# A hybrid decoder layer on eight cores: loading the query weights earlier and running the output projection in two halves of token tiles

## The chip, the cores and the metric

The kernel runs on the 8 cores of one Trainium2 chip. Every core runs the same program on its own part of the batch; no core waits for another. The time is device microseconds (us) of the slowest core, smaller is better. TensorE (PE) multiplies matrices, VectorE (DVE) and ScalarE (ACT) do elementwise work, GpSimd (POOL) and SyncE (SP) here only issue DMAs.

## The reference, cut to what matters

```python
proj = jnp.einsum('bld,de->ble', x, w_in)
gb, gc, h, z_c, q, k, v, z_a, gate_c, gate_a = jnp.split(proj, SPLIT_OFFSETS, axis=-1)
conv_out, conv_state = short_conv(gc * h, conv_prev, conv_w)
y_c = jax.nn.silu(z_c) * gb * conv_out
...
o, k_state, v_state = attend_fn(q, k, v)
y_a = jax.nn.silu(z_a) * o
merged = (jax.nn.sigmoid(gate_c) * jnp.einsum('blc,cd->bld', y_c, w_conv_out)
          + jax.nn.sigmoid(gate_a) * jnp.einsum('bla,ad->bld', y_a, w_attn_out))
out = jnp.einsum('bld,de->ble', merged, w_out)
y = layer_norm(ALPHA * x + out, ln_g, ln_b)
```

x has 2048 features. There are 8 prompts of 2048 tokens and 128 sample sequences of 8 tokens, so one core has one prompt (16 tiles of 128 tokens) and 16 samples (one more tile of 128 tokens). The change touches the first step (the projection to q) and the last two (the product with w_out, and the layer norm of ALPHA times x plus that product).

## The kernel before, in words

A core works on its 17 tiles in two blocks (`BLOCKS`, line 18): block 0 has 8 prompt tiles and the sample tile, so 9 tiles; block 1 has 8 prompt tiles. In a block the stages follow each other:

- **x to xT** (lines 346 to 362): each tile of x is loaded by POOL as bf16 into a pair of scratch slots (two pairs, used in turn, so two tiles can be under way), transposed by PE in two halves of 8 transposes, and copied into `xT` by ACT and DVE. `xT` lies in the same memory (`big1`) as `pre`, the output of the block before, so the first copy waits until all y of that block is stored (the list `G1`).
- **q, k and v** (lines 381 to 425), the **attention and the short convolution** (to line 700), the **gate z_a** (705 to 716), all from `xT` and the weights `wa`.
- **The gated merge** (719 to 741) with the weights `wb`, which fills `mT`.
- **The output projection and the layer norm** (743 to 804) with the weights `wc`, four column blocks of 512.

All weights go through `wring`, a ring of two slots. `wload` (line 321) makes POOL issue a load into the slots in turn; the load waits until PE has done with the slot's old content. The weights lie in memory as f32 and become bf16 on the way, so a `wa` or `wc` load reads 4 MB and writes 2 MB. POOL issues in program order, so a load that waits holds back all POOL loads behind it. The same is true of SP, which issues the f32 loads and all stores.

The output projection goes over the column blocks (`nb_`, line 778), and within each over all tiles of the block. For a tile and a column block, PE runs one group of 16 matmuls into a PSUM bank (there are 8 banks); SP loads the 128x512 piece `x32` of x, called residual piece here, into one of four scratch slots (256 KB); DVE adds the two into `pre` (line 790) and takes the statistics of the piece before (`ln_stats`). In the last column block a tile is complete: `ln_a` (line 754) finishes its statistics on DVE and normalizes it on ACT, and `ln_b` (line 768) multiplies and adds the learned rows on DVE, after which SP stores the tile of y (1 MB). In the program, `ln_a` of tile ti-2 and `ln_b` of tile ti-3 stand behind the group of tile ti; the last ones stand behind the loop.

```python
if nb_ == 3:
    ln_a(ti - 2)
    ln_b(ti - 3)
```

So SP has the store of a tile of y, which waits for `ln_b`, ahead of the load of the next residual piece.

Of the kernel before, what the change touches and what calls it, by code (L numbers as in the profile page):

```python
# [9 lines left out]
ALU = mybir.AluOpType  # L10
# [5 lines left out]
ALPHA = float(2.0 ** 0.25)  # L16
# [137 lines left out]
def _mm(out, lhsT, rhs, start, stop, tp=None):  # L154
    if tp is None:
        return lambda e: e.matmul(out, lhsT=lhsT, rhs=rhs, start=start, stop=stop)  # L156
    return lambda e: e.matmul(out, lhsT=lhsT, rhs=rhs, start=start, stop=stop, tile_position=tp)  # L157
# [14 lines left out]
def _stt(out, in0, scalar, in1, op0, op1):  # L172
    return lambda e: e.scalar_tensor_tensor(out=out, in0=in0, scalar=scalar, in1=in1, op0=op0, op1=op1)  # L173
# [14 lines left out]
def build_nc():  # L188
# [8 lines left out]
    x_d = din("x", [NTOK, D])  # L197
# [3 lines left out]
    wa_d = din("wa", [52, 128, 16 * 128])  # L201
    wb_d = din("wb", [16, 128, 48 * 128])
    wc_d = din("wc", [4, 128, 16 * 512])
# [16 lines left out]
    with ExitStack() as es:  # L220
        k = K(nc, es)
# [6 lines left out]
        wring = sb("wring", [128, 2, 8192], BF16)  # L228
# [21 lines left out]
        pre = big1[:, :].bitcast(F32).rearrange("p (t d) -> p t d", d=D)  # L250
        mT = big2[:, 0:16 * TMAX].rearrange("p (k t) -> p k t", k=16)
# [15 lines left out]
        def scr_f32(s0, nslots):  # L267
            return scr[:, s0:s0 + nslots, :].rearrange("p s e -> p (s e)").bitcast(F32)
# [6 lines left out]
        def ts(s0, n=1):  # L275
            return T_scr[s0:s0 + n]

        T_bank = [Trk(excl=True, bank_id=i) for i in range(8)]
        T_w = [Trk(), Trk()]
# [7 lines left out]
        T_m = [[Trk() for _ in range(3)] for _ in range(16)]  # L287
        T_pre = [[Trk() for _ in range(4)] for _ in range(9)]
# [3 lines left out]
        G1 = T_xT + sum(T_yc, []) + sum(T_ya, []) + sum(T_pre, [])  # L292
        G2 = sum(T_q, []) + sum(T_kT, []) + T_v + sum(T_m, [])

        def bank(b):
            return ps[:, b, :]

        def bankb(b):
# [17 lines left out]
             reads=[T_bank[b0]], writes=[T_const])  # L316
# [4 lines left out]
        def wload(src_ap, nelem, nb4=0):  # L321
            s = wdma_i[0] % 2
            wdma_i[0] += 1
            dst = wring[:, s, 0:nelem]
            if nb4:
                dst = dst.rearrange("p (b e) -> p b e", b=nb4)
            k.dma("pool", dst, src_ap, writes=[T_w[s]])
            return s
# [3 lines left out]
        try:  # L332
            for bi, (ptiles, has_s) in enumerate(BLOCKS if not os.environ.get("KSTOP") else BLOCKS[:1]):
                ntl = len(ptiles) + (1 if has_s else 0)
# [6 lines left out]
                def nt_of(ti):  # L341
                    return ti // 4

                k.dma("sp", mg[:, 0, :], mp_d[:, :], writes=[T_mg])
                k.dma("sp", mg[:, 1, :], mo_d[:, :], writes=[T_mg])
                for ti in range(ntl):
                    s = ti % 2
                    xb = scr_bf(2 * s, 2)
                    k.dma("pool", xb, x_d[rows[ti]:rows[ti] + 128, :], writes=ts(2 * s, 2))
                    for hf in range(2):  # L350
                        b = k.nb()
                        fns = [_tr(bankb(b)[:, j * 128:(j + 1) * 128], xb[:, (hf * 8 + j) * 128:(hf * 8 + j + 1) * 128], identb[:])
                               for j in range(8)]
                        k.group(fns, reads=ts(2 * s, 2) + [T_const], writes=[T_bank[b]], extra=consts_ready)
                        eng = "act" if hf == 0 else "dve"
                        src = bankb(b).rearrange("p (j t) -> p j t", j=8)
                        dst = xT[:, hf * 8:(hf + 1) * 8, ti * 128:(ti + 1) * 128]
                        wr = [T_xT[nt_of(ti)]] + (G1 if (ti == 0 and hf == 0) else [])
                        if eng == "act":
                            k.op("act", _act(dst, src, AF.Copy), reads=[T_bank[b]], writes=wr)  # L360
                        else:
                            k.op("dve", _cp(dst, src), reads=[T_bank[b]], writes=wr)
# [16 lines left out]
                    return k.op("dve", _cp(dst, src), reads=reads, writes=writes)  # L379

                for qh in range(2):
                    slot = wload(wa_d[qh * 4:(qh + 1) * 4].rearrange("b p e -> p b e"), 8192, 4)
                    for bq in range(4):
                        c = qh * 4 + bq
                        for nti in range(nnt):
                            b, o, n = proj_group(slot, bq, nti)
                            wr = [T_q[c][nti]] + (G2 if (qh == 0 and bq == 0 and nti == 0) else [])
                            evac_copy(qT[:, c, o:o + n], bank(b)[:, 0:n], [T_bank[b]], wr)
# [360 lines left out]
                def ln_stats(ti, cc):  # L749
                    st_ = stt_[:, ti * 48:ti * 48 + 24].rearrange("p (c s) -> p c s", c=4)  # L750
                    k.op("dve", lambda e_, o_=st_[:, cc, :], i_=pre[:, ti, cc * 512:(cc + 1) * 512]: e_.bn_stats(out=o_, in_=i_),  # L751
                         reads=[T_pre[ti][cc]] + ts(4, 1), writes=[T_lnst[ti][cc]])

                def ln_a(ti):
                    if ti < 0 or ti >= ntl:
                        return
                    st_ = stt_[:, ti * 48:ti * 48 + 24].rearrange("p (c s) -> p c s", c=4)
                    mv = stt_[:, ti * 48 + 32:ti * 48 + 34]
                    rs = stt_[:, ti * 48 + 40:ti * 48 + 42]
                    k.op("dve", lambda e_, o_=mv, i_=st_: e_.bn_aggr(out=o_, in_=i_), reads=T_lnst[ti] + ts(4, 1), writes=[T_lnmv[ti]])  # L760
                    k.op("act", _act(rs[:, 0:1], mv[:, 1:2], AF.Ln, bias=LN_EPS), reads=[T_lnmv[ti]] + ts(4, 1), writes=[T_lnmv[ti]])
                    k.op("act", _act(rs[:, 0:1], rs[:, 0:1], AF.Exp, scale=-0.5), reads=ts(4, 1), writes=[T_lnmv[ti]])
                    k.op("act", _act(rs[:, 1:2], mv[:, 0:1], AF.Identity, scale=rs[:, 0:1]), reads=ts(4, 1), writes=[T_lnmv[ti]])
                    k.op("act", lambda e_, o_=rs[:, 1:2]: e_.mul(o_, o_, -1.0), reads=ts(4, 1), writes=[T_lnmv[ti]])
                    k.op("act", _act(pre[:, ti, :], pre[:, ti, :], AF.Identity, scale=rs[:, 0:1], bias=rs[:, 1:2]),
                         reads=[T_lnmv[ti]], writes=T_pre[ti])

                def ln_b(ti):
                    if ti < 0 or ti >= ntl:
                        return  # L770
                    k.op("dve", _tt(pre[:, ti, :], pre[:, ti, :], gb[:, 0, :], ALU.mult), reads=[T_mg], writes=T_pre[ti])
                    k.op("dve", _tt(pre[:, ti, :], pre[:, ti, :], gb[:, 1, :], ALU.add), reads=[T_mg], writes=T_pre[ti])
                    k.dma("sp", y_d[rows[ti]:rows[ti] + 128, :], pre[:, ti, :], reads=T_pre[ti], final=True)
# [1 line left out]
                k.dma("sp", mg[:, 0, :], g_d[:, :], writes=[T_mg])  # L775
                k.dma("sp", mg[:, 1, :], b_d[:, :], writes=[T_mg])
                xl_i = [0]
                for nb_ in range(4):
                    slot = wload(wc_d[nb_], 8192)
                    wv = wring[:, slot, :].rearrange("p (k j) -> p k j", j=512)  # L780
                    for ti in range(ntl):
                        xs = xl_i[0] % 4
                        xl_i[0] += 1
                        x32 = scr_f32(xs, 1)
                        k.dma("sp", x32, x_d[rows[ti]:rows[ti] + 128, nb_ * 512:(nb_ + 1) * 512], writes=ts(xs, 1))
                        b = k.nb()
                        k.group([_mm(bank(b)[:, :], mT[:, kc, ti * 128:(ti + 1) * 128], wv[:, kc, :], kc == 0, kc == 15) for kc in range(16)],
                                reads=[T_w[slot]] + [T_m[e][nt_of(ti)] for e in range(16)], writes=[T_bank[b]])
                        wr = [T_pre[ti][nb_]] + (G1 if (nb_ == 0 and ti == 0) else [])
                        k.op("dve", _stt(pre[:, ti, nb_ * 512:(nb_ + 1) * 512], x32, ALPHA, bank(b)[:, :], ALU.mult, ALU.add),  # L790
                             reads=ts(xs, 1) + [T_bank[b]], writes=wr)
                        if pend_bn[0] is not None:
                            ln_stats(*pend_bn[0])
                        pend_bn[0] = (ti, nb_)
                        if nb_ == 3:
                            ln_a(ti - 2)
                            ln_b(ti - 3)
                ln_stats(*pend_bn[0])
                pend_bn[0] = None
                ln_a(ntl - 2)  # L800
                ln_b(ntl - 3)
                ln_a(ntl - 1)
                ln_b(ntl - 2)
                ln_b(ntl - 1)

            b = k.nb()
            fns = [_tr(bank(b)[0:34, c * 128:(c + 1) * 128], csall[:, c, :], identf[:]) for c in range(4)]
# [98 lines left out]
```

How the kernel before makes its waits and increments, by code:

```python
    def emit(self, eng):  # L59
        for waits, fn, inc in self.ops:
            for sem, val in waits:
                eng.wait_ge(sem, val)
            ins = fn(eng)
            if inc is not None:
                ins.then_inc(inc[0], inc[1])
```

## Time and profile before

| what | us |
|---|---|
| runs shown, unprofiled | 2193.76 and 2337.89, median 2265.82 |
| profiled execution, its own time | 2198.23 |
| its span on the slowest core (core 7) | 2196.7 |
| spans of all cores | 2177.5 to 2196.7 |

The profile is of one execution. The stretches of core 7 in it, in us from the start of the span: block 0 starts its q projection at 66 and its output projection at 1030; block 1 starts its q projection at 1263 and its output projection at 2022; the span ends at 2197. The granted TensorE clock is given as a share of the full 2.4 GHz; 0.50 is the lower level, 1.2 GHz.

### The profile page before, as it was taken

The numbers are of one execution on the slowest core, as the hardware profiler recorded it, in microseconds if no ns is written. First come the engines' busy times: TensorE is split into PE (matmuls) and PEld (weight loads), VectorE is DVE, ScalarE is ACT, GpSimd is POOL, SyncE is SP. The second block draws the span as 40 slices with busy tenths as digits, with TensorE's granted clock in tenths as the row PEclk, the third lists the DMA queues.
The fourth block names the chain that finished last, engine by engine and source line by source line (L and its number), as shares of the span: only waits on it lengthen the run. The fifth ranks groups of instructions, "written<-read, shape, count | busy, mean of one in ns | idle before, by whom it ended". The sixth has DMA issues, their size and how long they took to land.

```text
span 2196.7 us, 29119 instructions; the slowest of 8 cores (2177.5 to 2196.7 us)
## 1 busy us (share of the span) xinstructions
PE 1854.9 (84%) x11400; PEld 942.6 (43%) x11400; DVE 653.3 (30%) x1152; ACT 421.9 (19%) x703; POOL 56.3 (3%) x96
## 2 busy tenths in 40 slices
PE   3790588799999999999990299898999999999980
PEld 2360444445555555555440246344444444444430
DVE  1010245543322122122345302345342112212346
ACT  1020234341111111110012202333321111110012
POOL 1000100000000000000000000000000000000000
PEclk9995699899999999999995599999999999999995
DMA  7514622224324334335634944242453344345733
GB/s 140 95 20 97 98 48 39 39 61 94 61 47 86 59 62 84 58 65 98 152 99 118 214 70 82 39 77 41 76 105 69 65 80 86 62 83 111 149 100 132
DMA packets 41387, 184.53 MB, mean 84 GB/s; under 512 B 3746, under 2 KB 8354, under 8 KB 32740
## 3 DMA queue, kind: packets, MB, share of 16 engines
q0 software_dynamic: 26304, 132.68, 35.1%
q1 hardware_dynamic: 14948, 49.97, 7.5%
q8 instruction: 93, 1.52, 0.3%
q14 instruction: 42, 0.34, 0.1%
HBM read 296.83 MB, written 22.42 MB: 145 GB/s over the span
## 4 chain that ended last, share of the span: by engine, by line
PE 81%; DMA 8%; DVE 5%; issue 3%; ACT 2%; SPq 1%; DVEq 0%; ACTq 0%; POOL 0%; POOLq 0%
PE ps L156 79%; DMA scr<-x 5%; DVE big L169 3%; DMA wring<-wa 2%; ACT scr L165 1%; DMA big<-msnew 1%; PE ps L161 1%; DVE scr L169 1%; SPq L137 1%; ACT L165 1%; PE ps L157 1%; DVE scr L751 0%; DVE scr L181 0%; ACT big L165 0%; DMA scr<-sc 0%
## 5 line engine op out<-in xcount | busy, mean ns | idle before, releaser
L156 PE MATMUL ps<-big,wring 128*128 128x512 bf16 (+1 forms) x7840 | 1490.6, 352 | 74.2 <-DVE scr L169 50.5
L156 PEld LDWEIGHTS ps<-big,wring 128*128 128x128 bf16 x7840 | 704.9, 99 | 818.7 <-issue 110.6
L165 ACT ACTIVATE scr<-ps 128x512 f32<-128x512 f32 (+3 forms) x432 | 228.1, 551 | 978.2 <-PE ps L156 940.6
L169 DVE TENSOR_TENSOR scr<-scr,ps 128x512 f32<-128x512 f32 (+1 forms) x240 | 145.7, 607 | 655.6 <-PE ps L156 565.4
L156 PE MATMUL ps<-wring,big 128*128 128x512 bf16 (+1 forms) x1696 | 269.4, 322 | 0.0
L156 PEld LDWEIGHTS ps<-wring,big 128*128 128x128 bf16 x1696 | 140.5, 98 | 128.4
L161 PE MATMUL ps<-identb,scr 128*128 128x128 bf16 x440 | 46.1, 281 | 115.8 <-DMA scr<-x 100.9
L165 ACT ACT_TABLE_LOAD x59 | 75.7, 1283 | 316.0 <-DVE scr L760 203.3
L165 ACT ACTIVATE big<-ps 128x1024 bf16<-128x1024 bf16 (+5 forms) x91 | 62.5, 688 | 371.6 <-PE ps L156 173.0
L169 DVE TENSOR_TENSOR scr<-scr,mg 128x512 bf16<-128x512 f32 (+1 forms) x128 | 80.6, 671 | 132.5 <-ACT scr L165 131.7
L173 DVE SCALAR_TENSOR_TENSOR big<-scr,ps 128x512 f32<-128x512 f32 x68 | 46.6, 686 | 184.2 <-DMA scr<-x 98.4
L161 PEld LDWEIGHTS ps<-identb,scr 128*128 128x128 bf16 x440 | 39.5, 129 | 124.0 <-issue 120.4
L156 PE MATMUL ps<-big,scr 128*128 128x65 bf16 (+1 forms) x624 | 31.5, 192 | 69.5 <-DVE scr L169 55.4
L169 DVE TENSOR_TENSOR big<-big,mg 128x2048 f32<-128x2048 f32 x34 | 76.9, 2268 | 4.7 <-ACT scr L165 2.9
L169 DVE TENSOR_TENSOR big<-scr 128x512 bf16<-128x512 f32 (+1 forms) x120 | 73.5, 612 | 12.7 <-DVE scr L169 0.2
L181 DVE CAST big<-ps 128x512 bf16<-128x512 f32 (+3 forms) x30 | 18.4, 612 | 157.7 <-PE ps L156 128.2
L156 PEld LDWEIGHTS ps<-big,scr 128*128 128x128 bf16 (+1 forms) x624 | 28.0, 100 | 84.2 <-issue 71.8
L169 DVE TENSOR_TENSOR big<-scr,big 128x512 bf16<-128x512 f32 (+1 forms) x56 | 29.0, 521 | 101.4 <-ACT scr L165 99.8
L173 DVE SCALAR_TENSOR_TENSOR scr<-scr,cwt 128x512 f32<-128x512 f32 (+1 forms) x80 | 53.5, 668 | 4.3
L751 DVE BATCH_NORM_STATS2 scr<-big 128x6 f32<-128x512 f32 x68 | 46.7, 686 | 0.0
L137 POOL DMA_DIRECT2D wring<-wa x26 | 19.3, 744 | 778.6 <-PE ps L156 748.0
L169 DVE TENSOR_TENSOR scr<-ps,esink 128x4 f32<-128x4 f32 x68 | 10.9, 160 | 85.0 <-PE ps L156 82.9
(46 smaller groups left out, 269.9 us busy)
## 6 DMA issues: line engine op xcount, KB each, us to landing
wring<-wa POOLq DMA_DIRECT2D x26, 2048.0 KB, 16.1
wring<-wb POOLq DMA_DIRECT2D x32, 1536.0 KB, 12.0
scr<-x SPq DMA_DIRECT2D x68, 256.0 KB, 5.1
y<-big SPq DMA_DIRECT2D x17, 1024.0 KB, 4.7
wring<-wc POOLq DMA_DIRECT2D x8, 2048.0 KB, 16.8
scr<-x POOLq DMA_DIRECT2D x17, 512.0 KB, 7.3
mg<-mprev SPq DMA_DIRECT2D x2, 1024.0 KB, 6.9
mg<-mown SPq DMA_DIRECT2D x2, 1024.0 KB, 12.0
```

Source lines behind the costliest of these rows:

```text
L137: s.add(lambda e, o=out, n=in_: e.dma_start(out=o, in_=n), deps, (sem, 16))
L156: return lambda e: e.matmul(out, lhsT=lhsT, rhs=rhs, start=start, stop=stop)
L157: return lambda e: e.matmul(out, lhsT=lhsT, rhs=rhs, start=start, stop=stop, tile_position=tp)
L161: return lambda e: e.transpose(out, in_, ident)
L165: return lambda e: e.activation(out=out, in_=in_, func=func, bias=bias, scale=scale)
L169: return lambda e: e.tensor_tensor(out=out, in0=in0, in1=in1, op=op)
L173: return lambda e: e.scalar_tensor_tensor(out=out, in0=in0, scalar=scalar, in1=in1, op0=op0, op1=op1)
L181: return lambda e: e.tensor_copy(out=out, in_=in_)
L751: k.op("dve", lambda e_, o_=st_[:, cc, :], i_=pre[:, ti, cc * 512:(cc + 1) * 512]: e_.bn_stats(out=o_, in_=i_), reads=[T_pre[ti][cc]] + ts ...
```

## The change

Two edits, both in the order in which the program is written; no arithmetic changes.

1. The first two `wa` loads, which hold the weights for q, are issued earlier on POOL: the first ahead of the block's x tiles, the second behind the issue of the second x tile. Before, both stood behind all x tiles.
2. The output projection goes over the first half of the tiles (tiles 0 to 3) with all four column blocks, then over the second half (5 tiles in block 0, 4 in block 1) with all four again. So each `wc` block is loaded twice, 8 loads in a block instead of 4. A tile that is complete puts its `ln_a`, and the `ln_b` of the tile before it, into a list, `lnq`; behind each group one entry of the list is taken out. What is left in the list stands behind the loop.

```diff
                 k.dma("sp", mg[:, 1, :], mo_d[:, :], writes=[T_mg])
+                pre_slots = [wload(wa_d[0:4].rearrange("b p e -> p b e"), 8192, 4)]
                 for ti in range(ntl):
                     s = ti % 2
                     xb = scr_bf(2 * s, 2)
                     k.dma("pool", xb, x_d[rows[ti]:rows[ti] + 128, :], writes=ts(2 * s, 2))
+                    if ti == 1:
+                        pre_slots.append(wload(wa_d[4:8].rearrange("b p e -> p b e"), 8192, 4))
...
                 for qh in range(2):
-                    slot = wload(wa_d[qh * 4:(qh + 1) * 4].rearrange("b p e -> p b e"), 8192, 4)
+                    slot = pre_slots[qh]
...
-                for nb_ in range(4):
-                    slot = wload(wc_d[nb_], 8192)
-                    wv = wring[:, slot, :].rearrange("p (k j) -> p k j", j=512)
-                    for ti in range(ntl):
...
-                        if nb_ == 3:
-                            ln_a(ti - 2)
-                            ln_b(ti - 3)
+                lnq = []
+                ln_last = [None]
+
+                def ln_ready(ti):
+                    lnq.append(lambda t=ti: ln_a(t))
+                    if ln_last[0] is not None:
+                        lnq.append(lambda t=ln_last[0]: ln_b(t))
+                    ln_last[0] = ti
+
+                halves = [list(range(0, ntl // 2)), list(range(ntl // 2, ntl))]
+                for tiles_h in halves:
+                    for nb_ in range(4):
+                        slot = wload(wc_d[nb_], 8192)
+                        wv = wring[:, slot, :].rearrange("p (k j) -> p k j", j=512)
+                        for ti in tiles_h:
...
+                            if pend_bn[0] is not None:
+                                ln_stats(*pend_bn[0])
+                                if pend_bn[0][1] == 3:
+                                    ln_ready(pend_bn[0][0])
+                            pend_bn[0] = (ti, nb_)
+                            if lnq:
+                                lnq.pop(0)()
                 ln_stats(*pend_bn[0])
+                ln_ready(pend_bn[0][0])
                 pend_bn[0] = None
...
+                while lnq:
+                    lnq.pop(0)()
+                ln_b(ln_last[0])
```

POOL's order at the start of block 0, before (-) and after (+); `scr<-x` are tiles of x, `wring<-wa` weight loads:

```order
 L137 DMA identb<-ident 128x128
-L137 DMA scr<-x 128x2048 x9
-L137 DMA wring<-wa 128x4x2048 x3
+L137 DMA wring<-wa 128x4x2048
+L137 DMA scr<-x 128x2048 x2
+L137 DMA wring<-wa 128x4x2048
+L137 DMA scr<-x 128x2048 x7
+L137 DMA wring<-wa 128x4x2048
 L137 DMA scr<-ck 128x4x256
```

One weight load moved ahead of all nine tiles of x, and one between the second and the third.

POOL's order where block 0 ends and block 1 begins; `wring<-wc` are the loads of the output projection:

```order
-L137 DMA wring<-wc 128x8192 x4
-L137 DMA scr<-x 128x2048 x8
-L137 DMA wring<-wa 128x4x2048 x13
+L137 DMA wring<-wc 128x8192 x8
+L137 DMA wring<-wa 128x4x2048
+L137 DMA scr<-x 128x2048 x2
+L137 DMA wring<-wa 128x4x2048
+L137 DMA scr<-x 128x2048 x6
+L137 DMA wring<-wa 128x4x2048 x11
```

There are four more `wc` loads, and here too one weight load stands ahead of the x tiles and one behind the second of them.

SP's order in the output projection of block 0; `scr<-x` are residual pieces here, `y<-big` stores of finished tiles:

```order
-L137 DMA scr<-x 128x512 x31
+L137 DMA scr<-x 128x512 x16
 L137 DMA y<-big 128x2048
-L137 DMA scr<-x 128x512
+L137 DMA scr<-x 128x512 x2
 L137 DMA y<-big 128x2048
-L137 DMA scr<-x 128x512
+L137 DMA scr<-x 128x512 x2
 L137 DMA y<-big 128x2048
-L137 DMA scr<-x 128x512
+L137 DMA scr<-x 128x512 x14
 L137 DMA y<-big 128x2048
```

Three stores moved from the end to behind the 16th, 18th and 20th of the 36 pieces; the fourth stands behind the 34th, two pieces follow it, and five stores stand at the end.

## Rows read from the trace of the kernel before

**Rows 1.** The head of the page.

```profile
span 2196.7 us, 29119 instructions; the slowest of 8 cores (2177.5 to 2196.7 us)
```

**Rows 2.** Output projection of block 0, timeline: start, duration, engine, line, operation, [idle before].

```profile
1030.13 124.48 PE L156 MATMUL ps<-wring,big 128*128 128x512 bf16 x576
...
1030.84 0.53 POOL L137 DMA_DIRECT2D wring<-wc  x1 [22.87 <-PE ps L156]
...
1049.69 0.69 DVE L173 SCALAR_TENSOR_TENSOR big<-scr,ps 128x512 f32<-128x512 f32 x1 [10.70 <-DMA scr<-x]
...
1061.92 0.53 POOL L137 DMA_DIRECT2D wring<-wc  x1 [30.55 <-PE ps L156]
...
1079.20 0.69 DVE L173 SCALAR_TENSOR_TENSOR big<-scr,ps 128x512 f32<-128x512 f32 x1 [6.07 <-DMA scr<-x]
```

**Rows 3.** The same timeline, where block 0's layer norm runs and ends.

```profile
1145.17 0.34 SPq L137 DMA_DIRECT2D y<-big  x1
...
1151.04 0.69 DVE L173 SCALAR_TENSOR_TENSOR big<-scr,ps 128x512 f32<-128x512 f32 x1 [6.00 <-DMA scr<-x]
...
1152.41 4.62 DVE L169 TENSOR_TENSOR big<-big,mg 128x2048 f32<-128x2048 f32 x2
...
1157.16 0.34 SPq L137 DMA_DIRECT2D y<-big  x1
...
1210.91 9.23 DVE L169 TENSOR_TENSOR big<-big,mg 128x2048 f32<-128x2048 f32 x4
...
1232.32 1.02 ACT L165 ACTIVATE big<-ps 128x1024 bf16<-128x1024 bf16 x1 [17.86 <-DMA y<-big]
```

**Rows 4.** PE's timeline at the start of block 1's q projection.

```profile
1262.66 7.57 PE L156 MATMUL ps<-big,wring 128*128 128x512 bf16 x22 [11.01 <-DMA wring<-wa]
```

**Rows 5.** Timeline of block 1's output projection and end.

```profile
2021.70 110.67 PE L156 MATMUL ps<-wring,big 128*128 128x512 bf16 x512
...
2022.40 0.53 POOL L137 DMA_DIRECT2D wring<-wc  x1 [20.19 <-PE ps L156]
...
2039.37 0.69 DVE L173 SCALAR_TENSOR_TENSOR big<-scr,ps 128x512 f32<-128x512 f32 x1 [2.30 <-DMA scr<-x]
...
2179.76 9.22 DVE L169 TENSOR_TENSOR big<-big,mg 128x2048 f32<-128x2048 f32 x4
```

**Rows 6.** Stretches: length, busy time by engine, granted clock, DMA share, GB/s.

```profile
core 7: us, PE busy (x) PEld busy (x) DVE busy (x) ACT busy (x) POOL busy (x), PEclk, DMA share, GB/s
...
1062.00:1093.00 31.00, 31.00 (x146) 14.03 (x144) 11.44 (x19) 0.00 (x0) 0.45 (x2) 1.00 0.67 145
1093.00:1125.00 32.00, 32.00 (x150) 14.52 (x149) 12.38 (x20) 0.00 (x0) 0.52 (x1) 1.00 0.64 140
...
1146.00:1150.00 4.00, 4.00 (x20) 1.84 (x19) 0.00 (x0) 0.00 (x0) 0.00 (x0) 1.00 0.93 320
...
1200.00:1262.00 62.00, 13.05 (x112) 11.37 (x112) 25.26 (x22) 17.08 (x23) 5.20 (x9) 0.50 0.93 198
```

**Rows 7.** PE's timeline in block 1's attention and convolution, after two waits.

```profile
1386.19 5.95 PE L156 MATMUL ps<-big,wring 128*128 128x512 bf16 x16 [4.21 <-DVE scr L169]
...
1407.65 5.30 PE L156 MATMUL ps<-big,wring 128*128 128x512 bf16 x16 [3.08 <-DVE scr L169]
```

**Rows 8.** POOL's timeline at the start of block 0.

```profile
1.55 0.66 POOL L137 DMA_DIRECT2D identb<-ident  x1 [0.85 <-POOLq L189]
9.22 1.06 POOL L137 DMA_DIRECT2D scr<-x  x2 [7.01 <-PE ps L161]
...
46.45 1.51 POOL L137 DMA_DIRECT2D wring<-wa  x2
```

**Rows 9.** PE's timeline at the start of block 0.

```profile
24.88 1.86 PE L161 MATMUL ps<-identb,scr 128*128 128x128 bf16 x16 [0.79 <-DMA scr<-x]
...
52.59 1.86 PE L161 MATMUL ps<-identb,scr 128*128 128x128 bf16 x16 [2.51 <-DMA scr<-x]
66.35 1.01 PE L156 MATMUL ps<-big,wring 128*128 128x512 bf16 x2 [11.89 <-DMA wring<-wa]
```

More of the change, by code:

```diff
@@ L777, in build_nc @@
                 xl_i = [0]
-                for nb_ in range(4):
-                    slot = wload(wc_d[nb_], 8192)
-                    wv = wring[:, slot, :].rearrange("p (k j) -> p k j", j=512)
-                    for ti in range(ntl):
[L782 to L794, printed above, removed]
-                        if nb_ == 3:
-                            ln_a(ti - 2)
-                            ln_b(ti - 3)
@@ new lines, in build_nc @@
+                lnq = []
[11 more added lines that the diff above has]
+                        for ti in tiles_h:
+                            xs = xl_i[0] % 4
+                            xl_i[0] += 1
+                            x32 = scr_f32(xs, 1)
+                            k.dma("sp", x32, x_d[rows[ti]:rows[ti] + 128, nb_ * 512:(nb_ + 1) * 512], writes=ts(xs, 1))
+                            b = k.nb()
+                            k.group([_mm(bank(b)[:, :], mT[:, kc, ti * 128:(ti + 1) * 128], wv[:, kc, :], kc == 0, kc == 15) for kc in range(16)],
+                                    reads=[T_w[slot]] + [T_m[e][nt_of(ti)] for e in range(16)], writes=[T_bank[b]])
+                            wr = [T_pre[ti][nb_]] + (G1 if xl_i[0] == 1 else [])
+                            k.op("dve", _stt(pre[:, ti, nb_ * 512:(nb_ + 1) * 512], x32, ALPHA, bank(b)[:, :], ALU.mult, ALU.add),
+                                 reads=ts(xs, 1) + [T_bank[b]], writes=wr)
+                            if pend_bn[0] is not None:
[5 more added lines that the diff above has]
+                                lnq.pop(0)()
@@ L798, in build_nc @@
                 ln_stats(*pend_bn[0])
+                ln_ready(pend_bn[0][0])
                 pend_bn[0] = None
[L800 to L804, printed above, removed]
+                while lnq:
+                    lnq.pop(0)()
+                ln_b(ln_last[0])
             b = k.nb()
```

## The prediction

> **What bounds the kernel now.** I read the page's head for the span, 2196.7 us [rows 1], then the chain of waits, which is PE for most of it, and then the timeline where the chain leaves PE. That is at four places, and the change touches all of them. First, at the start of block 0 PE waits 11.89 us for the q weights, once the last x tile is transposed [rows 9]. Second, in the last column block of each output projection the reader is to see a cycle of 12.0 us per tile (the store of y is issued at 1145.17, the next at 1157.16), where PE needs 3.46 us (124.48 us for 576 matmuls, times 16) [rows 2, 3]: SP issues the store when `ln_b` is done, the next residual piece only behind it, DVE gets that piece 5.9 us after the store's issue, then adds, takes statistics and runs `ln_b` for 4.62 us, and so on. Third, after this the layer norm ends at 1220.1, the last y is stored by 1232.3 (only then may ACT copy into `xT`), and the q projection of block 1 begins at 1262.7, of which the last 11.0 us wait for weights [rows 3, 4]. Fourth, the same cycle at the end of block 1, whose layer norm ends at 2189.0, 7.7 us ahead of the end of the span [rows 5].
>
> Behind PE there is a second resource. In a column block of 31 to 32 us the DMA engines are busy for 20.6 us (31 times 0.67, 32 times 0.64) [rows 6]. Such a stretch holds one `wc` load and 9 residual pieces. In the 4 us that hold one store of y and one piece (1.31 MB) the share is 0.93, so 3.7 us, or 2.84 us per MB: 0.74 us for a piece of 256 KB, 3.0 us for a store. This leaves 20.6 - 9 x 0.74 = 13.9 us for a load.
>
> **The change part by part.** I call a half's four column blocks its slots; 1030.1 and 2021.7 are the starts of the two output projections [rows 2, 5].
>
> *The second pass over wc.* A slot of four tiles takes PE 4 x 3.46 = 13.8 us, but brings 13.9 + 4 x 0.74 = 16.9 us of DMA work. What hid a load before, 31 us of matmuls, is gone, and PE waits for the transfers. A slot of five tiles: PE 17.3, DMA 17.6. In the second half three stores of y (3.0 us each) come in too.
> Block 0: slot 0 is loaded as before. The load of slot 1 is issued at 1030.84, and its end shows in the residual piece that comes behind it, at 1049.69 [rows 2]; so slot 1 starts at +19.5. Slots 2, 3 and 4 follow at 16.9 each, +70.2; slots 5, 6 and 7 at 17.6 + 3.0 each, so the last slot starts at +132.0. PE alone would start it at 4 x 13.8 + 3 x 17.3 = +107.
> Block 1: issue at 2022.40, piece at 2039.37 [rows 5], slot 1 at +17.7; three times 16.9, +68.4; three times 16.9 + 3.0, and the last slot starts at +128.1.
> After a wait PE is also slower for a while: behind 3.08 and 4.21 us 16 matmuls took 5.30 and 5.95 us instead of 3.46 [rows 7]. Here the matmuls wait for DMA anyway, so I count nothing for it; without that cover it would be up to 2.5 us for each of some 12 slots.
>
> *The layer norm.* Tiles 0 to 3 now finish beside the second half's matmuls. Their three `ln_b` (the fourth comes later) delay pieces on SP, but PE can go 8 PSUM banks ahead; cost nothing, with the cover the DMA wait. What is left is the tail of the last slot. In block 0, from its start: the third group ends at 10.4, its addition and statistics 1.3, `ln_b` of tile 3 4.65, so 16.3; store, piece and next addition 5.9, so 22.2; two more additions and statistics 2.6, `ln_b` 4.6; then four more `ln_b` with their small steps, 19: it ends 49 us into the slot. Behind the `lnq` entry stand the following residual pieces on SP, and DVE waits for those. The q weights of block 1 are now loaded just then, and pieces come late under a load (6.07 and 10.70 us of DVE's wait [rows 2]): I take 6 of 0 to 12. Layer norm ends at 132.0 + 55 = +187.0, that is 1217, 3 us earlier than before. The store of the last y: 12.2 us before, with the DMA engines 0.93 busy [rows 3, 6]; 5.9 when nothing else runs; I take 8, as most of the x tiles and both weight loads are in by then. So 1225.1 against 1232.3. From there before: 30.3 us to the q projection, 11.0 of it the weights, which are now there [rows 4]: 19.3, and the q projection starts at 1244.4. Against 1262.7 this is a gain of 18.3 us.
>
> *The end of block 1.* Four tiles: the same steps without the fifth, 43.5 us, and 2 for late pieces (no load runs beside it). 128.1 + 45.5 = +173.6, so 2195.3, and 7.7 to the end: 2203.0 against 2196.7. The second load of wc costs more here than the overlap gives: 6.3 us lost.
>
> *The early q weights in block 0.* POOL issues the first load at about 2.2 instead of 46.45 [rows 8]. But then the first x tiles, issued at 9.22, stand behind it in the same queue. The two mask tables (1 MB each, by the rate above 3.0 us each) run beside it. With 2 us from issue to transfer (an estimate: 17.0 us for the load of block 1 less 13.9 and the piece or two between [rows 5, 6]), the load and the tables end at 4.2 + 13.9 + 6.0 = 24, and a tile of x, a quarter of a load, at 27.5. The second tile is in at 31, then the second load at 45, and the third tile only behind that, at 48.3; its transposes started at 24.88 before. From there to the last transpose took 29.6 us before [rows 9]; 3 less now, as the fourth tile is right behind the third. The q projection starts at about 75 instead of 66.35: 8.7 us lost. Bounds: the tiles come as before, and the wait of 11.5 us goes (-11.5), or two full loads stay ahead (+12). I take the sum, as DMA engines can't be busy for two loads and leave room for tiles at once.
>
> *Sum:* -18.3 + 6.3 + 8.7 = -3.3 us, on the profiled execution's own 2198.2 us: **2195 us**. That execution lies near the shorter of the two runs shown; the median of the two, 2265.8, is 68 us above it, and my figure goes with the execution whose rows I used.
>
> A rule speaks against the first step. The Trainium skill ("DMA: Bandwidth & Descriptors", "Anatomy of one DMA") fits a load from GpSimd as 2.0 us plus its bytes over 436 GB/s. For the 4.19 MB read this gives an estimate of 11.6 us, below 13.8, and every reload would be hidden: the first rival. The trace does not agree here: 18.9 and 17.0 us between issue and the piece that comes in at the end of the load [rows 2, 5].
>
> **The rivals.** *1. The reloads hide.* If a load ends within its slot, slots last what PE needs. Block 0: 13.8 + 5.7 + 3 x 13.8 + 3 x 17.3, last slot at +112.8, 19.2 earlier than in my sum, no late pieces (6), store 5.9 (2): the q projection starts 45 us earlier than before. Block 1: 17.7 + 6 x 13.8 = +100.5, 27.6 earlier, with 2 for the pieces: the end comes 23 us earlier. With the 8.7 of the start: -60, 2138 us. For it: when I split the DMA time, the load is what is left over. Against: the 17 us of rows 5.
>
> *2. Slower: the residual pieces starve.* A piece issued just after a load came only when the load was over (issue 1061.92, piece 1079.20 [rows 2]), so with loads one behind the other one piece gets through per load, DVE falls behind, the 8 banks fill, PE holds the ring slot, and the next load starts late. It decides when a slot lasts much over 17 us: load and one piece 14.6, three more pieces 2.2, the group that waited 3.5, issue 2, together 22.3; with the fifth piece or a store of y 26. Last slots at 19.5 + 3 x 22.3 + 3 x 26 = +164 and 17.7 + 66.9 + 3 x 25.3 = +160.5, each 32 later: +14, +39 and +9, 2260 us. For it: rows 2. Against: a late load leaves a gap in which all four pieces come in. The Trainium skill (same page, "Queues, rings and completion order") says that a DMA engine takes turns between queues packet by packet, which is what would let one small piece last as long as a load.
>
> *3. The early load of block 0 does what it says.* Tiles are not held back, the q projection starts at about 55 (52.59 + 1.86 and a copy): -11.5 instead of +8.7, 2175 us. For it: before, the queue held only one or two tiles at a time. Against: the queue order.
>
> **How the numbers follow.** My forecast 0.60, rival 1 0.15, rival 2 0.12, rival 3 0.13. A measurement of this kernel can tell about 2% from no change, 44 us: faster is below 2154, slower above 2242. Faster: most of rival 1 and the low edge of the forecast, 0.17. Slower: most of rival 2, 0.11. Same: 0.72. The range takes in the bounds: last slots 12 us earlier or later in each block, late pieces 0 to 12, the start -11.5 to +12. It reaches to 2145, close to rival 1, and to 2235, part of the way to rival 2.
>
> **What would show it.** In the profile after: PE waiting for `wring<-wc` at the start of most slots, some 3 us each, and a DMA share near 1 through both output projections; the q projection of block 0 later than 66, near 75, with no wait for `wa` ahead of it but long waits for x; block 1's q projection near 1253 (1244.4 plus the 8.7); three y stores in the second half and five (four) at the end. It would be wrong if PE hardly waits for `wc` (rival 1), if PE waits for DVE in the output projection (rival 2), or if block 0's q projection starts ahead of 60 (rival 3).

## The result and the profile after

The changed kernel takes 1.0099 times as long as the kernel before (95% interval 1.0081 to 1.0116), 22 us on 2197. The forecast was 3 us faster. Some executions of every kernel here are disturbed and several per cent longer; ratios leave them out, so ratios are given and no medians.

The page of the profile after, its head and two of its parts (the DMA slices and the chain by line):

```profile
span 2214.1 us, 29140 instructions; the slowest of 8 cores (2197.0 to 2214.1 us)
...
DMA  9224632224324234235887924233252434436984
...
PE ps L156 73%; DMA scr<-x 9%; DMA wring<-wc 2%; DVE big L169 2%; ACT scr L165 2%; PE ps L161 1%; DMA big<-msnew 1%; DVE scr L169 1%; SPq L137 1%; ACT L165 1%; PE ps L157 1%; DVE big L173 0%; DVE scr L754 0%; DVE scr L181 0%; DMA scr<-sc 0%
```

The span answers to [rows 1]. In the chain, waits for tiles and pieces of x (`scr<-x`) now hold 9% (5% before), and waits for `wc`, which were not there, 2%. A slice of the DMA row is a fortieth of the span, 55 us: the slices wholly inside the output projections (20 and 21 in block 0, 38 and 39 in block 1) are at 8 and 9 tenths.

To see where the time went I cut every core's timeline at the same events and took the median over the 8 cores (us). "Stored" is the first copy into `xT`, which waits for the last store of y.

| stretch | before | forecast | after |
|---|---|---|---|
| start to block 0's q projection | 66.7 | 75 | 74.9 |
| from there to block 0's output projection | 957.9 | as before | 957.4 |
| output projection, first to last matmul | 124.5 | 149.3 | 158.4 |
| then to the end of the layer norm | 66.8 | 37.7 | 34.5 |
| then to the last y stored | 12.2 | 8 | 16.2 |
| then to the last transpose | 18.5 | 19.3 | 21.9 |
| then to block 1's q projection | 10.9 | 0 | -0.2 |
| from there to block 1's output projection | 758.3 | as before | 756.7 |
| output projection, first to last matmul | 110.7 | 141.9 | 144.8 |
| then to the end of the layer norm | 57.8 | 31.7 | 29.7 |
| then to the end | 7.8 | 7.7 | 7.7 |

Three of the four places came out as forecast: the start loses 8 us, the layer norm's tail shrinks, the end of block 1 loses 6 to 7. The end of block 0, where I forecast a gain of 18 us, gains 1: the output projection is 9 us longer than I said, and the last store of y takes 8 us longer. Summed, the medians make 10 us; the slowest core's span went up by 17.4. The two profiled executions show less than the other runs. There the middle of the 8 cores is 2207 us, against 2188 to 2191 for the kernel before (as run beside the experiments), and the slowest core lies 9 us above the middle instead of 6 to 7. In the profiled execution before, the middle was 2194.6. So most of the 22 us is lost on all cores. In which stretch the 6 to 9 us lie that the profiled executions don't show stays open.

PE's timeline of the slowest core (core 1) through block 0's output projection, which answers to the first line of [rows 2] (one unbroken stretch of 576 matmuls):

```profile
1036.39 13.98 PE L156 MATMUL ps<-wring,big 128*128 128x512 bf16 x64
1057.05 29.48 PE L156 MATMUL ps<-wring,big 128*128 128x512 bf16 x128 [6.69 <-DMA wring<-wc]
1091.86 32.60 PE L156 MATMUL ps<-wring,big 128*128 128x512 bf16 x144 [5.33 <-DMA wring<-wc]
1125.56 17.43 PE L156 MATMUL ps<-wring,big 128*128 128x512 bf16 x80 [1.10 <-DMA wring<-wc]
1149.80 5.02 PE L156 MATMUL ps<-wring,big 128*128 128x512 bf16 x16 [6.81 <-DVE big L173]
1159.92 5.08 PE L156 MATMUL ps<-wring,big 128*128 128x512 bf16 x16 [5.10 <-DVE big L173]
1172.64 29.71 PE L156 MATMUL ps<-wring,big 128*128 128x512 bf16 x128 [7.65 <-DVE big L173]
```

The first half waits for `wc`, as forecast. The second half waits for something else: three times for DVE's addition (L173), that is for a free PSUM bank. What DVE waits for there, in the timeline of all engines of the same core (this answers to [rows 3]):

```profile
1107.73 0.53 POOL L137 DMA_DIRECT2D wring<-wc  x1 [20.13 <-PE ps L156]
...
1116.16 0.34 SPq L137 DMA_DIRECT2D y<-big  x1
1116.65 1.07 SPq L137 DMA_DIRECT2D scr<-x  x2
1125.00 0.53 POOL L137 DMA_DIRECT2D wring<-wc  x1 [16.74 <-PE ps L156]
...
1130.72 0.69 DVE L173 SCALAR_TENSOR_TENSOR big<-scr,ps 128x512 f32<-128x512 f32 x1 [14.69 <-DMA scr<-x]
...
1133.23 4.67 DVE L169 TENSOR_TENSOR big<-big,mg 128x2048 f32<-128x2048 f32 x2
1138.03 0.34 SPq L137 DMA_DIRECT2D y<-big  x1
...
1148.96 0.69 DVE L173 SCALAR_TENSOR_TENSOR big<-scr,ps 128x512 f32<-128x512 f32 x1 [11.06 <-DMA scr<-x]
...
1165.09 0.34 SPq L137 DMA_DIRECT2D y<-big  x1
...
1171.81 0.69 DVE L173 SCALAR_TENSOR_TENSOR big<-scr,ps 128x512 f32<-128x512 f32 x1 [6.85 <-DMA scr<-x]
...
1214.10 0.75 POOL L137 DMA_DIRECT2D wring<-wa  x1
...
1228.29 9.22 DVE L169 TENSOR_TENSOR big<-big,mg 128x2048 f32<-128x2048 f32 x4
...
1253.15 1.02 ACT L165 ACTIVATE big<-ps 128x1024 bf16<-128x1024 bf16 x1 [21.32 <-DMA y<-big]
```

A store of y leaves SP at 1116.16, two pieces right behind it, and the first addition with a new piece is at 1130.72: 14.6 us, where the same steps took 5.9 before [rows 3]. A `wc` load is under way all that time. Then `ln_b`, and the next store starts the same again (1138.03 to 1148.96, 10.9 us). When the third store leaves, at 1165.09, the last `wc` load has been in since 1162.25, and the same steps take 6.7 us. Over the 8 cores, from such a store to the first addition with a piece behind it took 11.1 us on average (6.7 to 14.6, three stores a core); in the kernel before it took 6.0 (5.5 to 6.8, the first store of block 0). The old cycle of 12.0 us per tile is back, inside the second half, and it is 22 us long (1116.16 to 1138.03). Further down, the second q load is issued at 1214.10 in the middle of the last stores, and the last y is stored 15.6 us after the last `ln_b` (1228.29 + 9.22 to 1253.15).

DMA share and granted clock of stretches of that core (columns as in [rows 6]): the first half; the 14.6 us behind the first store; the stretch with the later waits for DVE; and out of it, the time from the end of the last `wc` load to the third store, and the start of the matmuls behind the third wait.

```profile
1057.00:1092.00 35.00, 29.62 (x129) 12.97 (x130) 11.31 (x18) 0.00 (x0) 1.06 (x2) 0.94 0.90 186
...
1116.16:1130.72 14.56, 13.46 (x63) 5.93 (x62) 0.00 (x1) 0.00 (x0) 0.53 (x1) 1.00 0.93 207
...
1150.00:1173.00 23.00, 10.25 (x33) 3.65 (x32) 7.38 (x8) 3.00 (x5) 0.00 (x0) 0.80 0.74 169
...
1162.25:1165.09 2.84, 2.75 (x11) 0.96 (x9) 2.60 (x2) 0.00 (x0) 0.00 (x0) 0.88 0.00 0
...
1172.64:1176.00 3.36, 3.36 (x8) 1.17 (x9) 3.36 (x7) 0.00 (x0) 0.00 (x0) 0.50 0.57 176
```

The DMA engines are 0.90 busy in the first half, where before they were at 0.64 to 0.67, and 0.93 while the store and its pieces take 14.6 us. The 0.74 of the stretch with the later waits is a mean: in 2.84 us of it they have nothing to do (share 0.00), because the last `wc` load is in and the pieces stand on SP behind a store that waits for `ln_b`.

The granted clock is 0.80 in the mean of that stretch. At the start of the matmuls behind the third wait, after 7.65 us without one, it is 0.50, the lower level. Matmuls behind a wait take longer: 5.02 and 5.08 us for 16 of them, instead of 3.46. Without their waits, the matmuls of block 0's output projection take 133.0 us (median over the cores) instead of 124.5, those of block 1's 120.5 instead of 110.7.

PE's and POOL's timelines at the start of block 0, core 1 (they answer to [rows 8, 9]):

```profile
29.27 1.87 PE L161 MATMUL ps<-identb,scr 128*128 128x128 bf16 x16 [20.21 <-DMA scr<-x]
32.34 1.86 PE L161 MATMUL ps<-identb,scr 128*128 128x128 bf16 x16 [1.21 <-DMA scr<-x]
47.94 1.86 PE L161 MATMUL ps<-identb,scr 128*128 128x128 bf16 x16 [13.74 <-DMA scr<-x]
...
72.75 1.86 PE L161 MATMUL ps<-identb,scr 128*128 128x128 bf16 x16 [2.30 <-DMA scr<-x]
74.41 15.96 PE L156 MATMUL ps<-big,wring 128*128 128x512 bf16 x78
```

```profile
2.21 0.76 POOL L137 DMA_DIRECT2D wring<-wa  x1
9.60 1.05 POOL L137 DMA_DIRECT2D scr<-x  x2 [6.63 <-PE ps L161]
10.64 0.77 POOL L137 DMA_DIRECT2D wring<-wa  x1
```

The wait of 11.89 us for `wa` is gone; in its place PE waits 20.21 us for the first tile, behind the first weight load (5.83 before), and 13.74 us for the third, behind the second (0.79 before [rows 9]).

### The profile page after: what moved, and what is told of

Read it like the earlier page. It is cut to its first block, busy times and chain, and to the rows that moved or that the text cites. A ratio compares the mean times of both kernels' runs of the same rounds, so it can differ in the third digit from the quotient of the medians.

```text
span 2214.1 us, 29140 instructions; the slowest of 8 cores (2197.0 to 2214.1 us)
## 1 busy us (share of the span) xinstructions
PE 1869.2 (84%) x11400; PEld 944.0 (43%) x11400; DVE 651.7 (29%) x1152; ACT 422.1 (19%) x703; POOL 60.5 (3%) x104
## 4 chain that ended last, share of the span: by engine, by line
PE 75%; DMA 13%; DVE 5%; issue 3%; ACT 2%; SPq 1%; DVEq 0%; ACTq 0%; POOLq 0%; POOL 0%
PE ps L156 73%; DMA scr<-x 9%; DMA wring<-wc 2%; DVE big L169 2%; ACT scr L165 2%; PE ps L161 1%; DMA big<-msnew 1%; DVE scr L169 1%; SPq L137 1%; ACT L165 1%; PE ps L157 1%; DVE big L173 0%; DVE scr L754 0%; DVE scr L181 0%; DMA scr<-sc 0%
## 5 line engine op out<-in xcount | busy, mean ns | idle before, releaser
L156 PE MATMUL ps<-wring,big 128*128 128x512 bf16 (+1 forms) x1696 | 287.2, 333 | 57.3 <-DVE big L173 30.1
L173 DVE SCALAR_TENSOR_TENSOR big<-scr,ps 128x512 f32<-128x512 f32 x68 | 46.2, 679 | 203.8 <-DMA scr<-x 156.1
L181 DVE CAST big<-ps 128x512 bf16<-128x512 f32 (+3 forms) x30 | 18.4, 612 | 131.9 <-PE ps L156 102.4
L173 DVE SCALAR_TENSOR_TENSOR scr<-scr,cwt 128x512 f32<-128x512 f32 (+1 forms) x80 | 53.4, 668 | 4.2
L165 ACT ACTIVATE scr<-scr 128x1 f32<-128x1 f32 x51 | 11.9, 233 | 180.6 <-DVE scr L763 177.1
L137 POOL DMA_DIRECT2D wring<-wa x26 | 19.4, 745 | 795.7 <-PE ps L156 722.6
## 6 DMA issues: line engine op xcount, KB each, us to landing
wring<-wc POOLq DMA_DIRECT2D x16, 2048.0 KB, 17.8
mg<-mown SPq DMA_DIRECT2D x2, 1024.0 KB, 10.9
```

What stands on the lines that cost most here:

```text
L137: s.add(lambda e, o=out, n=in_: e.dma_start(out=o, in_=n), deps, (sem, 16))
L165: return lambda e: e.activation(out=out, in_=in_, func=func, bias=bias, scale=scale)
L181: return lambda e: e.tensor_copy(out=out, in_=in_)
```

## The experiments

Each changes the kernel before, the kernel after or an earlier experiment in one respect. Where a mean of waits is given, it is over the 8 cores, from each core's view of who waited for whom. The stretches are medians, cut as in the table above.

**Each half of the change alone.** First, the early q loads without the halves:

```diff
+                pre_slots = [wload(wa_d[0:4].rearrange("b p e -> p b e"), 8192, 4)]
...
+                    if ti == 1:
+                        pre_slots.append(wload(wa_d[4:8].rearrange("b p e -> p b e"), 8192, 4))
...
-                    slot = wload(wa_d[qh * 4:(qh + 1) * 4].rearrange("b p e -> p b e"), 8192, 4)
+                    slot = pre_slots[qh]
```

> The kernel before with only the early q weight loads. Theory A (the two halves of the output projection made the change slower, the early loads are near nothing): block 0's q projection starts about 8 us later, as in the profile after (74.4 us), block 1's some 5 us earlier relative to its output projection, since the 11 us wait for wa goes but the second load now stands ahead of six x tiles; total 2195 to 2205 us. Rival B (the early loads made it slower, by standing in front of x tiles and stores of y at the block boundary): 2212 us or more.

Measured: 1.0022 (1.0011 to 1.0034), 5 us slower. Block 0's q projection starts at 74.5. At block 1's, the wait for `wa` falls from 10.9 to nothing, but the last y is stored 16.1 us after the layer norm instead of 12.2, and the transposes take 25.5 instead of 18.5: the 10.9 come back as 3.9 + 7.0. So the early loads cost 8 at the start and gain under 1 us at the boundary, less than the 5 that I gave them there.

Second, the halves without the early q loads (those three places put back as before):

> The change without the early q loads: halves only. Theory A: 2209 to 2222 us, close to the whole change. Rival B: 2190 to 2203 us; block 1's q projection starts 15 us or more earlier after the start of block 0's output projection than in the whole change (231 to 238 us there).

Measured: 1.0084 (1.0058 to 1.0109), 18 us slower: theory A, the halves cost most of it. That is the time of the slowest core. By the middle of the 8 cores, in the same runs, the halves alone cost 5 us and the early loads alone 7. With the halves, block 0's output projection takes 151.6 to 168.5 us in the profile, depending on the core, where it took 124.3 to 124.5 before; the slowest core is the one with 168.5. At the end of block 0 the last store takes 10.5 us after the layer norm and the transposes 18.4; with the early loads it is 16.2 and 21.9. That is where my 8 us for the store was wrong by most.

**Shorter rows.** The change, with every `wc` load cut into four:

```diff
-                        slot = wload(wc_d[nb_], 8192)
+                        slot = wload4(wc_d[nb_])
...
+            for q in range(4):
+                k.dma("pool", wring[:, s, q * 2048:(q + 1) * 2048], src_ap[:, q * 2048:(q + 1) * 2048],
+                      writes=[T_wq[s][q]], extra=[T_w[s].w] + list(T_w[s].r.values()))
```

> The change, with each wc load issued as four loads of 512 KB with rows of 4 KB instead of one with rows of 16 KB; bytes and order are the same. Theory P (residual pieces and stores of y get through only about one per wc load, because long rows of the load alternate with their short ones; DVE falls behind, the 8 banks fill and PE waits for DVE): a piece gets through in a quarter of a load, PE's waits for DVE in the output projections (some 13 to 20 us in block 0, 10 to 17 in block 1) mostly go, total 2195 to 2205 us. Rival V (the amount of DMA work sets the slots): slots stay near 17 us, total 2214 to 2222 us.

Measured: 1.0100 (1.0072 to 1.0128), the same as the change. The queue parts of the DMA view, block 0's output projection, core 1, of the change:

```profile
q0 software_dynamic: 1036, 14.80, 55.5%
...
wring<-wc POOLq DMA_DIRECT2D x7, 2048.0 KB, 18.4
```

and of this run:

```profile
q0 software_dynamic: 4038, 14.71, 57.8%
...
wring<-wc POOLq DMA_DIRECT2D x28, 512.0 KB, 14.4
```

The same bytes go in four times as many packets. DVE's waits for pieces fall from 82.8 to 53.7 us in that stretch, so pieces do get through sooner. But PE's waits for DVE only fall from 15.2 to 13.8, and those for `wc` rise from 10.6 to 16.5: what the pieces gain, the loads lose. Theory P falls: rows of a quarter of the length cost as much time. The Trainium skill ("DMA: Bandwidth & Descriptors", "Queues, rings and completion order") has an engine take turns between queues packet by packet; that agrees with the 82.8 and 53.7, and it did not change the sum.

**No second loads.** The change, with the second half's `wc` loads left out:

```diff
-                        slot = wload(wc_d[nb_], 8192)
+                        if tiles_h[0] == 0:
+                            slot = wload(wc_d[nb_], 8192)
+                        else:
+                            slot = 1 - slot
```

> The change without the four wc loads of the second half; the second half multiplies with whatever the two ring slots hold, so the sums of these tiles are others. Theories P and V: without the loads neither wait is left in the second half, PE needs 13.8 or 17.3 us per slot there, the three ln_b run beside it, total 2140 to 2165 us, 55 to 80 us below the whole change. Rival S (SP's order, stores of y ahead of residual pieces, is what stalls the second half): PE still waits for DVE there, total above 2185 us.

Measured: 0.9847 (0.9832 to 0.9863), 55 us below the change, inside the range of P and V. PE's waits for DVE fall to 0.7 us (block 0) and 0.0 (block 1), and the output projections take 138.0 and 116.7 instead of 158.4 and 144.8. Rival S, in the form in which I had put it, falls: SP's order alone, without the loads, doesn't stall PE. Over the cores, 6.4 us (5.5 to 8.3) now pass from a store to the addition with a piece behind it, nearly as before. It left open whether the loads alone stall PE.

**The pieces ahead of the stores.** The change, with each residual piece's load written three groups earlier on SP; nothing else moves:

```diff
+                xq = [(n2, t2) for th in halves for n2 in range(4) for t2 in th]
+                xn = [0]
+                def xahead(upto):
+                    while xn[0] < min(upto, len(xq)):
+                        n2, t2 = xq[xn[0]]
+                        k.dma("sp", scr_f32(xn[0] % 4, 1), x_d[rows[t2]:rows[t2] + 128, n2 * 512:(n2 + 1) * 512], writes=ts(xn[0] % 4, 1))
+                        xn[0] += 1
...
-                            k.dma("sp", x32, x_d[rows[ti]:rows[ti] + 128, nb_ * 512:(nb_ + 1) * 512], writes=ts(xs, 1))
+                            xahead(xl_i[0] + 3)
```

> The change, with the load of a residual piece written three groups ahead on SP, so ahead of the store of y that stood in front of it. Rival S (SP's order, a store of y that waits for ln_b in front of the pieces, makes the pieces late in the second half): PE's waits for DVE (15 us in block 0, 11.5 in block 1, means over the cores) mostly go, and so do a few us of the tail of the layer norm; total 2185 to 2203 us. Theory V (the pieces are late because the wc loads fill the DMA engines): the waits for wc and DVE together stay above 18 us in block 0, and total above 2207 us.

Measured: 0.9963 (0.9950 to 0.9976), 30 us below the change by the ratios (1.0099 less 0.9963). PE's timeline of its slowest core, block 0's output projection:

```profile
1036.96 13.98 PE L156 MATMUL ps<-wring,big 128*128 128x512 bf16 x64
1057.95 30.41 PE L156 MATMUL ps<-wring,big 128*128 128x512 bf16 x128 [7.01 <-DMA wring<-wc]
1094.80 32.52 PE L156 MATMUL ps<-wring,big 128*128 128x512 bf16 x144 [6.44 <-DMA wring<-wc]
1130.56 19.11 PE L156 MATMUL ps<-wring,big 128*128 128x512 bf16 x80 [3.24 <-DMA wring<-wc]
1150.96 17.43 PE L156 MATMUL ps<-wring,big 128*128 128x512 bf16 x80 [1.28 <-DMA wring<-wc]
1171.36 19.11 PE L156 MATMUL ps<-wring,big 128*128 128x512 bf16 x80 [2.98 <-DVE big L173]
```

The three waits for DVE have become one of 2.98 us, and the matmuls end at +153.5 instead of +166. Means over the cores:

| PE waits in the output projection, us | block 0: for wc, for DVE | block 1: for wc, for DVE |
|---|---|---|
| the change | 10.6, 15.2 | 14.1, 11.5 |
| wc in quarters | 16.5, 13.8 | 14.3, 8.1 |
| no second loads | 8.8, 0.7 | 4.6, 0.0 |
| pieces ahead | 14.5, 2.5 | 17.5, 0.9 |

So the waits for DVE need both: a store of y in front of the pieces on SP, and `wc` loads that make each store and piece slow. Take away either, and PE's 8 banks cover the rest but for 0.7 and 2.5 us in block 0. DVE's waits for pieces stay at 82.5 us here (82.8 in the change); why PE no longer sees them is not shown, as the longest single one is no shorter (15.6 us, 14.7 in the change). The first half of theory V's expectation, 18 us or more of waits, is nearly met (17.0), its total is not.

**What the halves are for.** The kernel before with the same edit, one pass over `wc`, no early loads:

> The kernel before, with the load of a residual piece written three groups ahead on SP; one pass over wc, no early q loads. If SP's order alone makes the 12.0 us cycle of the last column block, DVE runs 6 us per tile there (addition 0.6, statistics 0.6 and 0.2, ln_b 4.6): layer norm ends some 36 us after the output projection's last matmul in block 0 instead of 66.8, and the end comes 20 to 25 us earlier: total 2140 to 2155 us. If the transfers themselves set the cycle (piece and store one behind the other): above 2180 us.

Measured: 0.9739 (0.9724 to 0.9754), 57 us faster than before. Timeline of its slowest core in the last column block (it answers to [rows 3]):

```profile
1146.39 0.34 SPq L137 DMA_DIRECT2D y<-big  x1
...
1147.55 4.62 DVE L169 TENSOR_TENSOR big<-big,mg 128x2048 f32<-128x2048 f32 x2
...
1152.08 0.68 DVE L173 SCALAR_TENSOR_TENSOR big<-scr,ps 128x512 f32<-128x512 f32 x1
1152.26 0.34 SPq L137 DMA_DIRECT2D y<-big  x1
```

The stores are 5.9 us apart instead of 12.0, and DVE's addition waits for nothing. The layer norm ends 34.6 us after the last matmul, as early as with the halves (34.5), and the matmuls take 124.5. So 32 of the 67 us of tail that the halves were to hide were SP's order. And the halves with the pieces ahead, no early loads:

> The halves without early q loads, pieces three groups ahead. If the halves themselves, free of SP's order, still cost their second loads and give nothing back: 30 to 50 us above the run with the pieces ahead alone (2143 us), so 2173 to 2193 us. If the halves are worth something once the pieces come early: below 2150 us.

Measured: 0.9886 (0.9868 to 0.9904), 32 us above the run without halves. The matmuls of block 0 take 147.4 instead of 124.5, and the tail 27.1 instead of 34.6: 23 us paid for 7.5. With four f32-read loads more in each block, the halves don't pay here.

**Early q weights where the DMA engines have room.** On top of the pieces ahead, only in block 1 and only the first q load, which then lies in the last column block:

```diff
+                pre_slots = []
+                if bi > 0:
+                    pre_slots.append(wload(wa_d[0:4].rearrange("b p e -> p b e"), 8192, 4))
```

> The kernel with pieces three groups ahead, and in block 1 alone the first q load ahead of the x tiles (the second behind them all). If early q weights only fail when they share the time of the x tiles and stores, this load lies in the last column block, where the DMA engines have room: the wait of 10.9 us for wa ahead of block 1's q projection goes without a later store of y or later x tiles: 8 to 11 us below the version with the pieces ahead alone. If they fail in any case: within 3 us of it.

Measured: 0.9678 (0.9661 to 0.9694), 13 us below the run with the pieces ahead alone, a little more than I expected. The wait for `wa` is gone, the last store takes 12.0 us and the transposes 18.8 (12.3 and 19.4 without it). While this load comes in, from 1124.6 to 1142 on the slowest core, the DMA share is 0.86. Then with the second load early too, behind the second tile as in the change:

> Pieces three groups ahead, one pass over wc, and in block 1 both q loads early, where the change puts them (ahead of the x tiles, and behind the second). If it is the second load, among the x tiles and the last stores of y, that ate the gain: the first copy into xT comes 14 us or more after the layer norm's end instead of 12.0, and the transposes take 23 us or more instead of 18.8, so 7 to 11 us above the run with the first load alone early. If not: within 3 us of it, 2126 to 2133 us.

Measured: 0.9749 (0.9728 to 0.9770), back at the pieces ahead alone. The last store takes 16.6 us and the transposes 27.0, as I had put it; by the ratios it is 16 us above the run with one early load, more than the 7 to 11 expected. POOL's timeline of the run with one early load (core 0), then with two (core 6), each its slowest core:

```profile
1124.60 0.75 POOL L137 DMA_DIRECT2D wring<-wa  x1 [30.57 <-PE ps L156]
1158.49 0.53 POOL L137 DMA_DIRECT2D scr<-x  x1 [33.14 <-DVE big L173]
1170.30 1.08 POOL L137 DMA_DIRECT2D scr<-x  x2 [11.28 <-DVE big L173]
...
1212.16 0.76 POOL L137 DMA_DIRECT2D wring<-wa  x1
```

```profile
1122.95 0.75 POOL L137 DMA_DIRECT2D wring<-wa  x1 [30.57 <-PE ps L156]
...
1170.24 0.76 POOL L137 DMA_DIRECT2D wring<-wa  x1 [1.05 <-issue]
1170.99 0.54 POOL L137 DMA_DIRECT2D scr<-x  x1
1179.46 0.53 POOL L137 DMA_DIRECT2D scr<-x  x1 [7.93 <-PE ps L161]
1209.09 0.53 POOL L137 DMA_DIRECT2D scr<-x  x1 [29.10 <-PE ps L161]
```

The second load, issued at 1170.24, stands in front of the third tile and takes 30.6 us to come in; the fifth tile is only issued at 1209.09. With one early load the eighth and last tile is issued at 1211.64. From 1170 to 1201 the DMA share is 0.98 with this load and 1.00 without it, so there is no room for it there. It is this load that ate the gain.

**Four buffers for tiles of x,** on top of the run with one early load:

```diff
-                    s = ti % 2
+                    s = 3 + ti % 4
```

> As the run with the pieces ahead and one early q load, and four pairs of scratch slots for the tiles of x instead of two, on slots that are free at that time. If the start of a block is bound by the wait of a tile of x for its slots (4.6 us per tile, where the transfer takes 3.5), block 0's q projection starts at 54 to 58 us instead of 66.7, and block 1's 5 to 10 us earlier: 15 to 20 us below. If it is bound by the DMA engines' work alone: under 5 us below.

Measured: 0.9689 (0.9655 to 0.9724), no difference from two buffers that the two runs behind the ratio (2126.3 and 2136.6 us) could show, so not the 15 to 20 us hoped for. Block 0's q projection starts at 55.5, as hoped, but in the profiled execution, the longer of the two, the stretch behind it took 975 and 979 us on two cores (957 to 964 on the others), and at the end of block 0 the transposes' 8.3 us (18.8 before) are paid for by the last store (19.5 instead of 12.0) and the layer norm (39.2 instead of 34.6). Why two cores took longer stays open.

## Why the prediction was wrong, point by point

- **The step that failed**, as I put it: "Their three `ln_b` (the fourth comes later) delay pieces on SP, but PE can go 8 PSUM banks ahead; cost nothing, with the cover the DMA wait." I had seen both halves of the mechanism, a store in front of the pieces and pieces that come late under a load, and priced each by itself. Together a store and the piece behind it took 11.1 us on average instead of 6.0, three times in a second half, and the 8 banks were used up: PE waited 15.2 us for DVE in block 0 and 11.5 in block 1, where I had counted nothing. With the pieces ahead block 0's projection takes 147.8 us, where my sum of loads, pieces and stores gave 149.3; so that sum holds in block 0, and 10.6 us of the 158.4 are this step.
- **The store of the last y**, 8 us as I took it, was 16.2. The reason given, "as most of the x tiles and both weight loads are in by then", was wrong for the second load. Without it the store took 10.5 to 12.0 (halves alone, one early load), so 8 was too little even then. The transposes, 21.9 instead of 19.3, belong to the same cause. These two and the step above make 9.1 + 8.2 + 2.6; the layer norm gave back 3.2. Together 16.7 us; the boundary itself is 17.3 us later than forecast, 231.6 us (a median) from the start of the output projection instead of 214.3. This takes the gain of 18.3 us at the end of block 0, and with it the whole forecast gain.
- **The start of block 0** was right, value and reason: 74.9 us for 75, and the runs without early loads there stay at 67 to 69.
- **The end of block 1** was right in its total (182.2 us for 181.3), but in part by two errors that cancel: with the pieces ahead its matmuls take 136.2 us, so my slots, 141.9, were 5.7 too long, and the waits for DVE (11.5) that I had not counted, 8.6 us of length, filled the gap. So the total is right by luck.
- **The tail of the layer norm**, 55 us from the start of the last slot, so 37.7 behind the last matmul, was 34.5: right to 3 us.
- **The clock**: I counted nothing for slower matmuls behind a wait, with the DMA wait as the cover. They took 8.5 us more than before in block 0's output projection and 9.8 in block 1's, beside the waits. With the pieces ahead they still took 6.5 and 6.7 more, in projections no longer than my sums, so there the cover held; 2 to 3 us of each block come on top of the waits for DVE.
- **Rival 1** (the reloads hide) fell: PE waits for `wc` in both blocks. Without the second loads 55 us of its prize are there; but a load takes 17.8 us from issue to landing (median of the profile after), where PE needs 13.8 for a slot of four tiles.
- **Rival 2** (pieces starve, banks fill, PE waits) named the wait that came, and I gave it 0.12 and 2260 us. Its cause was half right: the loads alone don't do it (17.0 us of waits remain with the pieces ahead, nearly all for `wc`), nor does the length of their rows.
- **Rival 3** (the early load of block 0 is free) fell, by 20 us at that place.

What stays open: in which stretches the middle of the cores lost 16 to 19 us in the runs, where the medians of the profiled stretches lose 10.

## What to carry to other kernels

Before tiles are reordered to hide a tail, ask what the tail is made of: here half of each 12 us step was a load written behind a store on the same queue, and moving the load three groups ahead took 57 us off where splitting the loop made it 18 us longer. A weight load issued early paid here where it lay beside the last column block, with no other weight load under way; between tiles and stores that everyone waits for, with a DMA share near 1, it moved the wait and added to it. And two delays that are each covered must be priced together, if they use the same cover (here the 8 banks). The best version measured, pieces ahead and one early q load in block 1, takes 0.9678 of the time of the kernel before.

## What the runs showed of the hardware that was not expected

A store of y with a piece behind it took 5.9 us with no load under way (6.7 behind the last `wc` load of the change), and 14.6 and 10.9 us while `wc` loads were under way, at a DMA share of 0.93 and 0.90; by the estimate in the prediction the store is 3.0 us of their work and a piece 0.74. And cutting the loads' rows to a quarter changed who waits (82.8 to 53.7 us of waits for pieces) and left the time the same.
